# The last norm of a diffusion block with its sums per token on the partitions

### What is the reference?

```python
def rmsnorm(x, w):
    xf = x.astype(jnp.float32)
    y = xf * lax.rsqrt(jnp.mean(xf * xf, axis=-1, keepdims=True) + NORM_EPS)
    return (y * w.astype(jnp.float32)).astype(x.dtype)

def swiglu(h, w_gate, w_up, w_down):
    return (jax.nn.silu(h @ w_gate) * (h @ w_up)) @ w_down
...
        x = x + g2 * swiglu(modulate(rmsnorm(x, norm_ffn[i]), sh2, sc2),
                            ffn_w_gate[i], ffn_w_up[i], ffn_w_down[i])
...
    return rmsnorm(x, final_norm)
```

### What was edited?

The squares of a tile become TensorE's stationary operand and one column of ones the moving one, so the sums come out with tokens on the partitions, one column wide. A tile's product is placed after the next tile's group. Root and reciprocal then work on one column. Two products of that column, broadcast, with the identity spread the reciprocals over all partitions into two PSUM banks. VectorE multiplies the first half of the output straight from one bank. ScalarE copies the other bank to SBUF, GpSimd multiplies the second half with it, and the second store is issued from ScalarE's queue. The running sum `sq_sum` is left out for this last norm.

```diff
@@ tensor
+        def end_sum(k):
+            pe.wait_ge(sq_set, 3 + KD * (N_END - N_FFN0) + k + 1)
+            return mm(ps[:, STAT, 0:1], sq[:, k, MINE], ones[:, 0:1], start=k == 0, stop=k == KD - 1)
...
             for m in range(KD):
                 group([(hid[:, f, 0:cols], (hid_set, first_hid + f + 1) if m == 0 else None) for f in range(FT)], cols)
+                if norm == N_FFN1 and m > 0:
+                    end_sum(m - 1)
...
         ffn(3, N_FFN1, 1, PAST1, OWN, H_FFN1)
-        strip_sum(N_END)
+        end_sum(KD - 1).then_inc(ss_mm, 1)
+        pe.wait_ge(end_inv, 1)
+        mm(ps[:, STAT, 0:P], rs_end[:, 0:1].broadcast_to([P, P]), ident, start=True, stop=True).then_inc(end_bc, 1)
+        mm(ps[:, 7, 0:P], rs_end[:, 0:1].broadcast_to([P, P]), ident, start=True, stop=True).then_inc(end_bc, 1)
@@ scalar
-        deviation(N_END, D)
+        act.wait_ge(ss_mm, N_END + 1)
+        nc.scalar.activation(sd_end[:], ps[:, STAT, 0:1], ACT.Sqrt, bias=eps_c[:], scale=1.0 / D).then_inc(sd_set, 1)
+        act.wait_ge(end_bc, 1)
+        nc.scalar.copy(rstd[:, MINE], ps[:, STAT, 0:P]).then_inc(end_row, 1)
+        act.wait_ge(y_pool, 1)
+        act.dma_start(y[:, 4:KD, :], h[:, 4:KD, MINE]).then_inc(out_done, 16)
@@ vector, residual
-            if m >= 2:
+            if m >= 2 and x_first != X_DOWN1:
@@ vector, the end
-        inverse(N_END)
-        for n in range(2):
-            ks = slice(4 * n, 4 * n + 4)
-            dve.wait_ge(xs_set, 3 * KD + 4 * n + 4)
-            TT(h[:, ks, MINE], h[:, ks, MINE], rstd[:, MINE].unsqueeze(1).broadcast_to([P, 4, OWN]), ALU.mult)\
-                .then_inc(y_set, 1)
+        dve.wait_ge(sd_set, N_END + 1)
+        nc.vector.reciprocal(rs_end[:], sd_end[:]).then_inc(end_inv, 1)
+        dve.wait_ge(xs_set, 3 * KD + 4)
+        dve.wait_ge(end_bc, 2)
+        TT(h[:, 0:4, MINE], h[:, 0:4, MINE], ps[:, 7, 0:P].unsqueeze(1).broadcast_to([P, 4, P]), ALU.mult)\
+            .then_inc(y_set, 1)
@@ gpsimd, the end
+        pool.wait_ge(xs_set, 4 * KD)
+        pool.wait_ge(end_row, 1)
+        nc.gpsimd.tensor_tensor(h[:, 4:KD, MINE], h[:, 4:KD, MINE], rstd[:, MINE].unsqueeze(1).broadcast_to([P, 4, P]),
+                                ALU.mult).then_inc(y_pool, 1)
@@ sync
-        for n in range(2):
-            sp.wait_ge(y_set, n + 1)
-            ks = slice(4 * n, 4 * n + 4)
-            sp.dma_start(y[:, ks, :], h[:, ks, MINE]).then_inc(out_done, 16)
+        sp.wait_ge(y_set, 1)
+        sp.dma_start(y[:, 0:4, :], h[:, 0:4, MINE]).then_inc(out_done, 16)
         sp.wait_ge(out_done, 32)
```

More of the change, by code:

```diff
@@ L165, in build @@
     sd, rstd = S("sd", STRIP), S("rstd", ROW)
+    sd_end, rs_end = S("sd_end", 1), S("rs_end", 1)
     sq_sum = S("sq_sum", STRIP)
@@ L277, in build @@
     own_v, own_a = sem("own_v"), sem("own_a")
+    end_inv, end_bc, end_row, y_pool = (sem(n) for n in "end_inv end_bc end_row y_pool".split())
     def kv_bank(t):
```

### Where does the old version spend its time?

The page is one execution under the profiler, slowest core; times in us unless marked ns, Lnnn a source line. Parts: engine busy times, 40 slices in busy tenths (PEclk is TensorE's granted clock), DMA queues, the critical chain, the costliest instruction groups (busy, mean ns, idle before and its releaser), DMA issues.

```text
span 486.8 us, 10351 instructions; the slowest of 8 cores (483.5 to 486.8 us)
## 1 busy us (share of the span) xinstructions
PE 457.7 (94%) x3820; PEld 424.7 (87%) x3820; DVE 252.7 (52%) x612; ACT 110.9 (23%) x260; POOL 25.8 (5%) x49
## 2 busy tenths in 40 slices
PE   7989999999799999999998788999999999999994
PEld 6778897566479999999997788999999999999993
DVE  2487688776665557665642331677733243441112
ACT  3443547434244220101020000000012100102000
POOL 0110100101001000100000000000000000000000
PEclk9999999999899999999998999999999999999997
DMA  7999999999999999999999999999999999999931
GB/s 214 315 337 333 332 319 332 321 338 325 336 310 287 326 331 330 335 323 337 330 332 336 326 340 331 330 338 326 339 325 333 336 335 332 335 333 333 333 111 44
DMA packets 22450, 152.83 MB, mean 314 GB/s; under 512 B 2416, under 2 KB 3840, under 8 KB 4352
## 3 DMA queue, kind: packets, MB, share of 16 engines
q1 hardware_dynamic: 16640, 110.21, 69.2%
q0 software_dynamic: 5760, 41.95, 25.4%
HBM read 151.62 MB, written 0.52 MB: 313 GB/s over the span
## 4 chain that ended last, share of the span: by engine, by line
PE 80%; DMA 10%; DVE 3%; issue 2%; another core or an unknown queue 2%; ACT 1%; DVEq 0%; SPq 0%; ACTq 0%; POOLq 0%
PE ps L782 61%; DMA ada_ring<-ada 5%; DMA xt<-x_all 5%; PE ps L502 3%; PE ps L690 2%; PE ps L518 2%; PE ps L719 1%; DVE ada_ring L1095 1%; PE ps L443 1%; PE ps L697 1%; PE ps L804 1%; PE ps L712 1%; PE ps L529 1%; PE ps L542 1%
## 5 line engine op out<-in xcount | busy, mean ns | idle before, releaser
L782 PE MATMUL ps<-h,wx 128*128 128x131 f32 (+2 forms) x1312 | 148.6, 274 | 0.0
L782 PEld LDWEIGHTS ps<-h,wx 128*128 128x128 f32 x1312 | 147.8, 190 | 0.0
L1095 DVE SCALAR_TENSOR_TENSOR ada_ring<-ada_ring,cs_l 128x1024 f32<-128x1024 f32 x80 | 94.8, 1220 | 5.8 <-DMA ada_ring<-ada 5.6
L782 PE MATMUL ps<-hid,wx 128*128 128x128 f32 (+1 forms) x512 | 58.6, 275 | 5.1 <-DMA wx<-stream 4.1
L782 PEld LDWEIGHTS ps<-hid,wx 128*128 128x128 f32 x512 | 57.8, 191 | 5.6 <-issue 5.6
L782 PE MATMUL ps<-h,wk 128*128 128x131 f32 (+2 forms) x480 | 54.3, 274 | 0.0
L782 PEld LDWEIGHTS ps<-h,wk 128*128 128x128 f32 x480 | 54.1, 190 | 0.0
L1335 DVE SCALAR_TENSOR_TENSOR x<-ps,mods,x 128x130 f32<-128x130 f32 (+1 forms) x32 | 11.2, 351 | 72.4 <-PE ps L782 71.7
L1050 ACT ACTIVATE gate_s<-gate_r 128x130 f32<-128x130 f32 (+1 forms) x44 | 17.7, 403 | 128.6 <-DVE gate_r L1353 128.4
L782 PE MATMUL ps<-hid,wk 128*128 128x130 f32 (+1 forms) x320 | 38.7, 283 | 5.7 <-DMA wk<-stream 5.7
L782 PEld LDWEIGHTS ps<-hid,wk 128*128 128x128 f32 x320 | 37.9, 198 | 6.4 <-issue 6.4
(11 more groups left out here) (175 smaller groups left out, 408.1 us busy)
## 6 DMA issues: line engine op xcount, KB each, us to landing
wx<-stream SPq DMA_DIRECT2D x61, 1024.0 KB, 39.1
ada_ring<-ada POOLq DMA_DIRECT2D x40, 1024.0 KB, 14.7
wk<-stream SPq DMA_DIRECT2D x25, 1024.0 KB, 38.3
ada_ring<-ada SPq DMA_DIRECT2D x8, 1024.0 KB, 17.1
xt<-x_all SPq DMA_DIRECT2D x5, 1024.0 KB, 24.4
uq_w<-attn_w SPq DMA_DIRECT2D x1, 2048.0 KB, 34.9
dq_w<-attn_w SPq DMA_DIRECT2D x1, 1024.0 KB, 28.6
dkv<-w_dkv SPq DMA_DIRECT2D x1, 768.0 KB, 17.1
```

What stands on the lines that cost most here:

```text
L782: last = mm(ps[:, g % BANKS, 0:cols], weight(), a, start=k == 0, stop=k == len(parts) - 1)
L1095: STT(out=row, in0=row, scalar=1.0, in1=cs[0][:], op0=ALU.mult, op1=ALU.mult, accum_out=mods[:, col:col + 1]).then_inc(ada_d, 1)
```

### How fast was the old version?

| | |
|---|---|
| time, median of 3 runs | 484.65 us (483.83 to 485.05) |
| time of the profiled execution | 488.33 us |
| its span on the slowest core | 486.8 us (cores: 483.5 to 486.8) |
| TensorE busy | 457.7 us, 94% of the span |
| VectorE busy | 252.7 us, 52% |
| ScalarE busy | 110.9 us, 23% |
| GpSimd busy | 25.8 us, 5% |
| TensorE's share of the chain that ended last | 80% |
| last group's end, and the end of the span | 478.89 us and 486.8 us |

### What happened to the run time?

New time over old: 1.0021, so close to no change.

| | before | after |
|---|---|---|
| median, 21 runs each | 484.46 us | 485.74 us |
| ratio of the undisturbed runs | 1 | 1.0021 (95%: 1.0011 to 1.0031) |
| time of the profiled execution | 488.33 us | 485.61 us |
| its span, slowest core | 486.8 us | 484.0 us |
| mean span of all cores in the timed executions | 481.2 us | 482.5 us |

(Some executions in both columns were disturbed, at over 500 us, by a lower clock on one die; the ratio leaves these executions out, and the mean spans leave out the four cores of that die.)

A forecast was written before the change was run, and what follows sets the result against it. The prediction took TensorE to pace the last down-projection, followed by a serial tail of 7.9 us. With 1.3 us added and 0.5 to 0.7 gained, it forecast 0.7 us slower, 485.3 us, range 484.0 to 486.7.

The forecast's parts named there:

- TensorE sets the pace of the product: Second feed-forward's down-projection, the last product: TensorE's 116 records run through 13.12 us without a wait.
- a one-column product costs 0.185 us and seven are on the path, 1.3 us in all: Between the last product's eight groups: seven one-column matmuls at 0.185 us, priced from the token sums, add 1.3 us.
- the sum, root and reciprocal get about 1.3 us shorter: Tail after the product: sum gains 0.45 us, root goes from 0.37 to about 0.28, reciprocal gains 0.8.
- the spread and the copy cost 1.0 us: Tail, after the reciprocal: spread's handover and matmul add 0.6 us, ScalarE's copy with its handover 0.4 us.
- two start times of the second transfer: Tail: the second transfer starts about 4.35 us after the product, where it started at 4.9.
- GpSimd takes about 1.3 us for its half: Tail, output's second half: about 1.3 us for 512 elements, from 0.99 us for 384.
- this gain of some 0.5 us: End of the tail: the second transfer starts some 0.5 us earlier after the product; the first doesn't end the kernel.
- The strongest way to the other side: Product and tail: narrow matmuls hide half their cost behind neighbouring loads, tail shrinks 1.5 us by quicker GpSimd; 483.8 us.

The follow-up runs named there:

- the late column on GpSimd: Kernel with both output halves multiplied by VectorE, plus a GpSimd copy of one column after ScalarE's copy of the reciprocals, read by nobody; tail 7.21 us.

### Why the forecast of a small loss was right, and which of its steps failed

**The main cause of the measured 1.0 us.** It is the one-column products placed between the groups of the last down-projection, where TensorE had no idle time: they lengthened the product by 1.33 us on every core (34.40 to 35.73 us from the first of the product's eight residual additions to the last, seven periods). With them taken out and VectorE's running sum put back, the seven periods were 34.40 us again; with each given twice they were 37.07. Against this the tail after the product gave back only 0.06 us. The sum of 1.27 us lies within the timed 0.5 to 1.5 and agrees with the cores' mean span over all timed executions, which grew by 1.3 us (481.2 to 482.5). The forecast time was right, but partly by luck: two errors in the price of the products cancelled, and a gain of 0.5 us that did not come was small beside the range.

**That TensorE sets the pace of the product** was right: every narrow product was paid for, with nothing hidden but the one behind the last group.

**That a one-column product costs 0.185 us and seven are on the path, 1.3 us in all**, was right in its total alone. Each cost 0.22 us, as much as one of 128 columns, and six were on the path: the seventh runs while VectorE and ScalarE make the last square. The two misses cancelled, which was luck. The price was read from two narrow products in a row, whose matmuls started 0.37 us before the next, wider ones. That distance understates the price: with each narrow product given twice, two of them again stood 0.37 us before the next stretch and yet lengthened the period by 0.45. The better row was the product's own pace, 0.223 us for 128 columns. That both cost the same says that a narrow product does not pay by its columns. No run changed the width of the weights, so whether it pays for the weight load or a fixed cost of each matmul was not separated here. The Trainium skill, in "TensorE: Matmul & The Clock Gate", section "LDWEIGHTS (loading the stationary operand)", gives a weight load as about its columns divided by 1.2, in ns; an estimate from that figure is 107 ns for 128 columns and 213 ns for the two records of one float32 product. The trace agrees within 5%: the records come every 0.112 us. With the squares as the stationary operand each product loads 128 columns of weights, however narrow its result.

**That the sum, root and reciprocal get about 1.3 us shorter** was right in size: the reciprocal ended 1.88 us after the start of the last residual addition instead of 3.31, 1.4 us earlier. The sum's products started 0.90 us after the last residual's start instead of 1.09 and there were two records instead of four; the root took 0.26 us for 0.37, the reciprocal 0.16 for 0.97.

**That the spread and the copy cost 1.0 us** was nearly right: from the reciprocal's end to GpSimd's start there were 1.11 us, where 0.17 us had stood between the reciprocal and VectorE's multiplications. These 0.17 us are missing from the forecast's list of terms, which adds up to a gain of 0.33 us, but are within its two start times of the second transfer, 4.9 and 4.35 us.

**That GpSimd takes about 1.3 us for its half** was close (1.17), and so was the moment when its store starts: 4.24 us after the start of the last residual addition, where the second one before started at about 4.85, a gain of 0.6.

**That this gain of some 0.5 us reaches the end** is the step that failed. The forecast let the kernel end with the second transfer and put nothing for the end of GpSimd. The engines meet at the end of the program once each has drained (each finishes this last instruction before it signals the others), and GpSimd's drain ended 3.4 us after its multiplication, while the store needed 2.6 us from its issue to its landing. The end came 0.9 us after the landing where it had come 0.3 to 0.4 after it before. With GpSimd's half moved to VectorE and all else kept, the tail from the last residual addition to the end was 7.16 us instead of 7.78, at nearly the same issue time of the store. The handover to GpSimd thus cost what all the shortened steps had gained, though nothing of the work it did was late. That ScalarE's queue stores slowly was not the reason: it issued the store in that run too.

**The strongest way to the other side**, narrow products half hidden and a tail shorter by 1.5 us, failed on both counts: none of a product's 0.22 us was hidden within the stream, and the tail shrank by 0.06 us with GpSimd's drain in it and by 0.7 without.

**How sure the order of the variants is.** The timed ratios can't rank them. With VectorE doing both halves it was 1.0022 (0.9999 to 1.0045) and with the running sum put back 1.0015 (1.0002 to 1.0028), and both overlap that of the change. Two other measures agree on the order. The two stretches of the trace add up to 42.24 us before, 43.51 with the change, 42.89 with both halves on VectorE and 42.58 with the running sum. The mean spans of the cores over all timed executions are 481.2, 482.5, 482.05 and 481.8 us, each with a standard error of 0.1. Neither variant is as fast as the kernel before.

What stays open is what GpSimd's drain spends its time on, and whether both remedies together, the running sum and VectorE for both halves, would beat the kernel before: no run has both. An estimate from the stretches is 42.58 - 0.62 = 41.96 us, against 42.24.

### What carries over to other kernels?

Making the big operand the stationary one to get a narrow result doesn't make the product cheap: here one result column cost as much as 128. Count products, not result columns, and put such products only where TensorE waits anyway, as behind the last group here. Before an engine that had been idle for long gets the last piece of work, look at its drain and at the meeting at the end of the program, for the kernel here ended with the later of the last landing and the last drain. And when executions differ by more than the change, compare the stretches that the change touches, core by core.

### What did the runs show of the hardware that was not expected?

GpSimd's drain at the end of the program ended 3.3 to 3.4 us after its last operation, for an operation of 0.19 us and for one of 1.17. VectorE's ended at 479.8 us in the kernel after, within 0.1 us of the end of its last operation (479.73).

TensorE's clock can fall in the short tail and make the spread dearer. In the kernel after, the two products that spread the reciprocal ran at a granted clock of 0.5, the lower of its two levels (1.2 GHz), on core 5, and at 0.92, nearly the full level (2.4 GHz), on core 3. The windows of core 5, then of core 3 (stretch, its length, busy us and instructions of TensorE's matmuls, weight loads, VectorE, ScalarE and GpSimd, the granted clock, the DMA share and GB/s):

```profile
476.00:477.00 1.00, 0.33 (x2) 0.24 (x2) 0.16 (x1) 0.26 (x1) 0.00 (x0) 1.00 0.00 0
477.00:478.00 1.00, 0.90 (x4) 0.93 (x4) 0.00 (x0) 0.04 (x1) 0.00 (x0) 0.50 0.00 0
```

```profile
478.00:479.00 1.00, 0.68 (x4) 0.52 (x4) 0.10 (x1) 0.20 (x1) 0.00 (x0) 0.92 0.00 0
479.00:480.00 1.00, 0.00 (x0) 0.00 (x0) 0.69 (x1) 0.06 (x1) 0.79 (x1) 0.50 0.00 0
```

On both, TensorE had idled 0.9 us before the last narrow product and 0.8 us before the spread, so the length of the gaps doesn't tell the two apart, and why the clock fell on one is not shown. On core 5 the first spreading product took 0.77 us instead of 0.46 and the tail was 8.02 us instead of 7.78. One core of eight showed this fully in the kernel after, one with both halves on VectorE (tail 7.68 for 7.16), one with the running sum (8.39 for 8.18), two with the late column on GpSimd (7.57 and 7.65 for 7.21), and none with the narrow products doubled. Chains that come back to TensorE after such gaps carry this risk of 0.2 to 0.5 us; the kernel before had no product behind the reciprocal.
